# Gate products of all steps ahead of up products, q and k rows two deep in another slot, and the conv norm's product inside the attention of a two-layer hybrid decoder step

### Which function is being tuned?

```
h = rmsnorm(x);  z = h @ w_in                      # 1024 -> 2560: q, k, v, a, gate of 512 columns each
q = rope(rmsnorm(q per sub-head of 64) * q_g);  k = rope(rmsnorm(k per sub-head) * k_g)
u = a * sigmoid(gate)
att  = differential attention, 4 heads of 128 (two softmaxes a head), over the tile's past;
       the 8 sampled tokens attend to 512 paged keys and values each
cnv  = silu(layernorm(depthwise_conv31(u) + b) * ln_g + ln_b)
x += concat(att, cnv) @ w_out
g  = rmsnorm(x); route each token to one of 4 groups, there to 2 of 4 experts
x += sum over its experts of gate * ((silu(g @ w_gate[e]) * (g @ w_up[e])) @ w_down[e])   # 1024 -> 512 -> 1024
```

### What does the change do?

Three parts.

1. In the experts, all gate steps of a unit come first and all up steps after the turning of the hidden rows. The gate steps wait for the gate weights alone. A further 1x1 product and a semaphore `gate_ps` signal the end of gate; SiLU waits for that one, the product with up for both.
2. `qk_rows` becomes two tiles deep and moves, with `qk_sq` and `rope`, from `probs` to ring slot 4, whose gate columns of w_in have been used by then. The wait of `rows_norm` is for the tile two before; the first exponent no longer waits for the stores; the squares no longer wait for the tile before, but the square root behind them waits until its divisors have been used. SP waits for all stores of keys ahead of its first expert loads.
3. `normalise` is split: the reciprocal stays, the product goes in two halves behind `softmax_a` of DVE's items n = 10 and n = 13.

```diff
-        qk_rows = probs[:, 0:2, :]
-        qk_sq = probs[:, 2:4, :]
+        qk_rows = ring[:, 4, 0:4 * AW].rearrange("p (b s n) -> p b s n", b=2, s=2)
+        qk_sq = ring[:, 4, 4 * AW:6 * AW].rearrange("p (s n) -> p s n", s=2)
-        rope = qk_sq[:, 0, :].rearrange("p (s n) -> p s n", s=4)
+        rope = ring[:, 4, 6 * AW:7 * AW].rearrange("p (s n) -> p s n", s=4)
@@ SP, ahead of the expert loads
+                for b in range(2):
+                    sp.wait_ge(k_out[b], 16 * K_OUTS[b] * l + 16 * K_OUTS[b])
+                sp.sem_inc(tick, 1)
@@ PE
-                def gate_up(u, ks):
+                def gate_or_up(u, j, ks=range(KC)):
                     b = u % 2
                     if ks[0] == 0:
-                        pe.wait_ge(xt_ok, l * 2 * UNITS + u * 2 + 2)
+                        if j == 0:
+                            pe.wait_ge(xt_ok, l * 2 * UNITS + u * 2 + 2)
                         for q in places_of(u):
-                            for j in range(2):
-                                landed(q, j)
+                            landed(q, j)
                     for k in ks:
-                        for j in range(2):
-                            for q, rows in zip(places_of(u), halves_of(u)):
...
+                        for q, rows in zip(places_of(u), halves_of(u)):
...
                     if ks[-1] == KC - 1:
                         pe.matmul(bank[7][0:1, 0:1], ones[:, 0:1], ones[:, 0:1], start=True, stop=True)\
-                            .then_inc(gu_ps, 1)
+                            .then_inc(gu_ps if j else gate_ps, 1)
...
                 for k in range(KC):
-                    gate_up(0, range(k, k + 1))
+                    gate_or_up(0, k // 4, range(2 * k % KC, 2 * k % KC + 2))
...
                     if u + 1 < UNITS:
-                        gate_up(u + 1, range(4))
+                        gate_or_up(u + 1, 0)
                     if u + 1 < UNITS:
                         turn_hidden(u)
-                        gate_up(u + 1, range(4, KC))
+                        gate_or_up(u + 1, 1)
@@ ACT
-                    if i >= 1:
-                        act.wait_ge(qsq_read, l * TILES + i)
-                    else:
-                        act.wait_ge(st_ps, l + 1)
...
                     act.drain()
+                    if i >= 1:
+                        act.wait_ge(qk_free, l * TILES + i)
...
-                    if n == 0:
-                        act.wait_ge(k_out, l * 80 + 80)
...
-                act.wait_ge(cn_ok, l + 1)
+                act.wait_ge(cn_ok, l * 2 + 2)
...
-                    act.wait_ge(gu_ps, l * UNITS + u + 1)
+                    act.wait_ge(gate_ps, l * UNITS + u + 1)
@@ DVE
-                    if i >= 1:
-                        v.wait_ge(k_out, l * 80 + 16 * i)
                     if i >= 2:
-                        v.wait_ge(qkt_ps, l * SAMPLE + i - 1)
+                        v.wait_ge(k_out[i % 2], 16 * K_OUTS[i % 2] * l + 16 * (i // 2))
+                    if i >= 3:
+                        v.wait_ge(qkt_ps, l * SAMPLE + i - 2)
...
-                def normalise():
+                def inverse_of_conv():
 
                     v.wait_ge(std_ok, l + 1)
                     v.reciprocal(rs_conv, rs_conv)
-                    v.drain()
-                    tt(conv[:, :, :], conv[:, :, :], rs_conv.unsqueeze(1).to_broadcast([P, CH, TOK]), ALU.mult)\
-                        .then_inc(cn_ok, 1)
+
+                def normalise(two):
+
+                    part = conv[:, two:two + 2, :]
+                    tt(part, part, rs_conv.unsqueeze(1).to_broadcast([P, 2, TOK]), ALU.mult).then_inc(cn_ok, 1)
...
+                    if n == 10 or n == 13:
+                        normalise(0 if n == 10 else 2)
...
                     v.wait_ge(silu_ok, l * UNITS + u + 1)
+                    v.wait_ge(gu_ps, l * UNITS + u + 1)
```

More of the change, by code:

```diff
@@ L65 @@
 MAX_SPILL = 8
+K_OUTS = ((TILES + 1) // 2, TILES // 2)
 SPILL_J = 4
@@ L433, in hybrid_step @@
         xt_ok = sem("xt_ok")
+        gate_ps = sem("gate_ps")
         gu_ps = sem("gu_ps")
@@ L637, in _ @@
             sp.wait_ge(v_out, DEPTH * 80)
-            sp.wait_ge(k_out, DEPTH * 80)
+            for b in range(2):
+                sp.wait_ge(k_out[b], DEPTH * 16 * K_OUTS[b])
         @block.tensor
@@ L734, in turn_qk @@
                         for h in range(HEADS):
-                            mm = turn(bank[5 + j][:, h * P:(h + 1) * P], qk_rows[:, j, h * P:(h + 1) * P], P)
+                            mm = turn(bank[5 + j][:, h * P:(h + 1) * P], qk_rows[:, i % 2, j, h * P:(h + 1) * P], P)
                     mm.then_inc(qkt_ps, 1)
@@ L1014, in landed @@
                     pe.wait_ge(slot_in[s], l * 16 * loads_of(s) + 16 * (load_of(q, j) + 1))
-                def gate_up(u, ks):
+                def gate_or_up(u, j, ks=range(KC)):
                     b = u % 2
                     if ks[0] == 0:
-                        pe.wait_ge(xt_ok, l * 2 * UNITS + u * 2 + 2)
+                        if j == 0:
+                            pe.wait_ge(xt_ok, l * 2 * UNITS + u * 2 + 2)
                         for q in places_of(u):
-                            for j in range(2):
-                                landed(q, j)
+                            landed(q, j)
                     for k in ks:
-                        for j in range(2):
-                            for q, rows in zip(places_of(u), halves_of(u)):
[L1026 to L1030, removed]
+                        for q, rows in zip(places_of(u), halves_of(u)):
+                            s = slot_of(q, j)
+                            mm = pe.matmul(bank[2 + 2 * b + j][rows, :], xe_t[:, b, k, rows],
+                                           slots[s][:, k * F:(k + 1) * F], start=(k == 0), stop=(k == KC - 1))
+                            if k == KC - 1:
+                                mm.then_inc(slot_used[s], 1)
                     if ks[-1] == KC - 1:
                         pe.matmul(bank[7][0:1, 0:1], ones[:, 0:1], ones[:, 0:1], start=True, stop=True)\
-                            .then_inc(gu_ps, 1)
+                            .then_inc(gu_ps if j else gate_ps, 1)
                 def turn_hidden(u):
@@ L1578, in rows_norm @@
                     v.drain()
-                    if i >= 1:
-                        v.wait_ge(k_out, l * 80 + 16 * i)
                     if i >= 2:
-                        v.wait_ge(qkt_ps, l * SAMPLE + i - 1)
+                        v.wait_ge(k_out[i % 2], 16 * K_OUTS[i % 2] * l + 16 * (i // 2))
+                    if i >= 3:
+                        v.wait_ge(qkt_ps, l * SAMPLE + i - 2)
                     for j in range(2):
-                        last = tt(qk_rows[0:n, j, :].rearrange("p (h d) -> p h d", d=HD),
+                        last = tt(qk_rows[0:n, i % 2, j, :].rearrange("p (h d) -> p h d", d=HD),
                                   bank[2 * (i % 2) + j][rows_at(t, j), :].rearrange("p (h d) -> p h d", d=HD),
@@ L1589, in rows_norm @@
                     for j in range(2):
-                        q4 = qk_rows[0:n, j, :].rearrange("p (h d) -> p h d", d=HD)
+                        q4 = qk_rows[0:n, i % 2, j, :].rearrange("p (h d) -> p h d", d=HD)
                         tt(q4, q4, head_rows[0:n, j:j + 1, :].to_broadcast([n, SUBS, HD]), ALU.mult)
                     v.drain()
-                    both = qk_rows[0:n, :, :].rearrange("p s (h d) -> p (s h) d", d=HD)
+                    both = qk_rows[0:n, i % 2, :, :].rearrange("p s (h d) -> p (s h) d", d=HD)
                     x1, x2 = both[:, :, 0:ROT], both[:, :, ROT:2 * ROT]
@@ L1679, in _ @@
                 score_sums(5)
-                normalise()
+                inverse_of_conv()
                 def softmax_a(n):
```

10 lines of the change are left out of this document (4 added, 6 removed).

### What does the profiler show before the change?

One profiled execution on the slowest core, in us unless ns is written; L12 is line 12 of the kernel. 1 busy time (PEld: TensorE's weight loads), 2 busy tenths in 40 slices (PEclk: granted clock), 3 DMA queues, 4 the chain that ended last, 5 costly groups with the idle time before them and its releaser, 6 DMA issues.

```text
span 1510.0 us, 15202 instructions
## 1 busy us (share of the span) xinstructions
PE 1304.7 (86%) x4730; PEld 632.1 (42%) x4730; DVE 631.5 (42%) x1272; ACT 230.9 (15%) x740; POOL 152.3 (10%) x79
## 2 busy tenths in 40 slices
PE   5999975889679999999569999657994899999993
PEld 3544433445333443444245444344453444444441
DVE  4579986532461110111046799866325511111100
ACT  2011323321100000000110123232301000000000
POOL 0002240000010111110100022400000001101001
PEclk9999996799889999999869999868997899999997
DMA  9501333375274998998870022324833759999973
GB/s 303 201 1 55 94 91 111 92 263 217 100 276 175 342 387 325 386 386 327 278 248 0 1 77 86 101 88 126 303 145 122 291 190 366 385 324 384 391 263 92
DMA packets 102125, 316.81 MB, mean 210 GB/s; under 512 B 10552, under 2 KB 11122, under 8 KB 101980
## 3 DMA queue, kind: packets, MB, share of 16 engines
q1 hardware_dynamic: 88576, 276.91, 49.4%
q0 software_dynamic: 8000, 24.26, 6.9%
q10 hardware_dynamic: 5468, 14.64, 2.6%
HBM read 292.75 MB, written 31.74 MB: 215 GB/s over the span
## 4 chain that ended last, share of the span: by engine, by line
PE 55%; DVE 18%; DMA 12%; DVEq 7%; issue 4%; SPq 1%; ACT 0%; POOLq 0%; POOL 0%; ACTq 0%
PE pair L1027 11%; PE pair L1054 9%; PE bank L1027 9%; PE pair L686 8%; PE pair L932 8%; DMA w_last<-in_w_up 6%; DVE conv L1568 4%; PE bank L645 3%; DVEq L1570 3%; DVE probs L1456 2%; DMA x_rows<-qk_t,rows_g 2%; DVE sc_dec L1629 2%; DVE conv L1552 1%; DMA ring<-in_w_up 1%; PE pair L805 1%
## 5 line engine op out<-in xcount | busy, mean ns | idle before, releaser
L1027 PE MATMUL pair<-ring,probs 128*128 128x512 f32 (+1 forms) x384 | 169.3, 629 | 9.5 <-DMA w_last<-in_w_up 7.3
L1456 DVE TENSOR_TENSOR probs<-bank,vec_g 128x512 f32<-128x512 f32 x52 | 33.5, 685 | 314.2 <-PE bank L645 314.2
L1027 PE MATMUL bank<-ring,probs 128*128 128x512 f32 (+1 forms) x352 | 147.2, 613 | 1.7 <-DMA w_last<-in_w_up 1.2
L686 PE MATMUL pair<-feat,ring 128*128 128x512 f32 x256 | 141.9, 648 | 0.9 <-DVE feat L1456 0.9
L717 PE MATMUL pair<-ring,feat 128*128 128x512 f32 (+1 forms) x320 | 135.2, 595 | 1.6 <-ACT v_rows L1194 1.6
L1054 PE MATMUL pair<-ring,v_rows 128*128 128x512 f32 (+1 forms) x320 | 126.9, 594 | 1.9 <-DVE qk_t L2012 1.9
L1390 POOL TENSOR_TENSOR w_last<-x 128x2048 f32<-128x2048 f32 x16 | 73.7, 4624 | 381.9 <-ACT x L1229 275.4
L1568 DVE SCALAR_TENSOR_TENSOR conv<-u_t,conv_w,conv 128x512 f32<-128x512 f32 x120 | 105.4, 919 | 5.2 <-issue 0.9
L1417 POOL DMA_INDIRECT x_rows<-qk_t,rows_g x32 | 49.6, 1550 | 520.6 <-DVE qk_t L2012 470.0
L1552 DVE SCALAR_TENSOR_TENSOR conv<-u_t,conv_w,conv 128x512 f32<-128x512 f32 x120 | 90.2, 751 | 17.2 <-issue 13.2
L1027 PEld LDWEIGHTS pair<-ring,probs 128*128 128x128 f32 (+1 forms) x384 | 61.7, 180 | 79.1 <-issue 71.3
(11 more groups left out here) (270 smaller groups left out, 1604.2 us busy)
## 6 DMA issues: line engine op xcount, KB each, us to landing
ring<-in_w_gate SPq DMA_DIRECT2D x24, 2048.0 KB, 21.1
ring<-in_w_up SPq DMA_DIRECT2D x22, 2048.0 KB, 21.6
ring<-in_w_down SPq DMA_DIRECT2D x20, 2048.0 KB, 12.9
ring<-in_w_in SPq DMA_DIRECT2D x10, 2048.0 KB, 14.5
x<-in_cache_k SPq DMA_DIRECT2D x64, 256.0 KB, 3.0
x<-in_cache_v SPq DMA_DIRECT2D x64, 256.0 KB, 2.9
feat<-in_w_down SPq DMA_DIRECT2D x8, 2048.0 KB, 21.1
w_last<-in_w_gate SPq DMA_DIRECT2D x6, 2048.0 KB, 15.9
```

The costliest lines, as they stand in the source:

```text
L686: pe.matmul(main[:, :], w, feat[:, k, 0:SEQ], start=(k == 0), stop=(k == KC - 1))
L1027: mm = pe.matmul(bank[2 + 2 * b + j][rows, :], xe_t[:, b, k, rows], slots[s][:, k * F:(k + 1) * F], start=(k == 0), stop=(k == KC - 1))
L1456: return v.tensor_tensor(out, in0, in1, op)
```

### How long did it take before?

| what | value |
|---|---|
| median of 3 runs | 1511.77 us (1511.41 to 1515.68) |
| profiled execution | 1512.05 us |
| its span, first to last instruction | 1510.0 us |
| mean granted clock of PE | 0.92 |
| busy: PE, DVE, ACT, POOL | 1304.7, 631.5, 230.9, 152.3 us |
| DMA | 316.81 MB |

### Did it help?

The kernel now needs 1.6% less time.

The changed kernel takes **1487.86 us** (median; 1485.61 to 1489.26) against 1512.35 for the kernel before (1511.41 to 1515.68): ratio 0.9837, 95% interval 0.9816 to 0.9858. The forecast was 1491.0, range 1485 to 1502. The profiled execution took 1486.89 us, its span is 1485.0, so 25.0 us of span are gone where the forecast had 21.0.

The account below looks back on a forecast made before the run. PE was taken to set the pace in the experts and DVE to be the chain before the attention. Gains of 10.3 (experts) and 10.7 us (conv product), 21.0 off 1512.05, gave 1491 us, range 1485 to 1502.

Parts of the forecast that it names:

- the marker: Experts: one added 1x1 product per unit signals gate, 24 on PE's chain at 0.12 us each, +2.9 us.
- the gaps: Experts: PE's waits for up weights before gate products vanish with gate steps first, -9.0 us over both layers.
- Rival (b): Experts: loads set the pace, unit 6's gap returns at units 7 to 11 with its clock loss; 1504.3 us, 10%.
- the slow pieces: Experts: pieces right behind unit 6's gap run slow because the clock fell there; without the gap, -4.2 us.
- one bank for a half: Experts: products writing one bank for a whole half instead of by turns cost 0, upper end 12.5 us.
- Rivals (d) and (e): Experts: paired unit's two experts no longer overlap, +84, 1575 us, 2%; 15 ns more a piece is real, 1503.6 us, 5%.
- DVE's idle: Before the attention: removing DVE's 2.17 us wait before the fifth tile gains 0, as POOL holds the products behind it.
- Rival (a): Before the attention: DVE's two products run beside POOL, so two-deep rows gain 4.3 us more; 1486.7 us, 6%.
- the other waits: Before the attention: removing the squares' wait and the first exponent's wait for the last store ends no idle, 0.
- The halves: Inside the attention: the two conv product halves, 1.2 us each, stay hidden, 0, upper end 4.8 us.
- rival (c): Inside the attention: both halves of the conv product land on the chain, +4.8 us; 1495.9 us, 12%.
- The clock: Attention: where PE's granted clock rises leaves 2 to 3 us a layer uncertain.

Follow-up runs that it names:

- wait_all: The changed kernel, but a unit's gate step waits for both the gate and up loads of its experts; 1497.71 us.
- no_marker: The changed kernel without the new 1x1 product, SiLU waiting for the end of up again; 1482.15 us, ratio 0.9790.
- half_left_out: The changed kernel with the two conv products inside the attention cut from 520 columns to 8, output wrong; 1488.50 us, ratio 0.9835.
- c_only: The kernel before with only the conv product moved into the attention in halves; 1498.51 us, ratio 0.9895.
- before_exp_later: The kernel before with five idle exponents a layer added ahead of the first real one on ACT; 1512.26 us, ratio 0.9999.
- before_load_early: The kernel before with two ACT waits swapped, the store's now ahead of the first maximum's; 1506.10 us, ratio 0.9949.
- a_only: The kernel before with only the gate steps put first, including the new 1x1 product; 1506.13 us, ratio 0.9954.
- b_and_c: The changed kernel with the gate-first order undone, keeping the two-deep rows and the split normalise; 1496.77 us, ratio 0.9887.
- keep_store_wait: The changed kernel with the wait for the rows' store put back ahead of the first exponent on ACT; 1487.59 us.

### Why was the prediction right, and where it was not?

**The place of each gain** was right. The experts and the head are shorter, the attention between them is not. The median came out 3 us below the forecast and inside the range, but that is in part luck: the marker was priced 2.7 us too low, and 6 us that no term of the forecast has went the other way. By terms:

- *Part 1, the gaps (-9.0) and what would take their place (nothing).* Right. All five gaps are gone, unit 11 waits for no load, and wait_all brings the large ones and 9.4 us back by a wait alone. Rival (b), the gap coming back as a wait for a load with its clock loss, is out. Its mechanism is nearer than "both fit, by 2 and 4 us" says, though: the margin was worked out at unit 11 and not at unit 7, and at unit 7 of layer 1 a wait for gate weights does appear, 0.38 us in no_marker and 0.21 in half_left_out. That was one of the forecast's signs of being wrong, at a size that changes nothing.
- *Part 1, the slow pieces (-4.2).* Right for the two profiles compared: between the down steps they differ by 8.5 us, and -8.9 of gaps, -4.2, and +5.0 for the markers there make -8.1. But it is not a price of the gap as such. I read "because the clock fell in the gap" from two cases; c_only and before_exp_later keep the gap of layer 1 without slow pieces behind it, and get 1.1 us of new wait at unit 7 in their place.
- *Part 1, the marker (+2.9).* The step that failed in size: "The one that there is stands on the chain with 0.12 us" took the marker's own time and not what it does to its neighbours. By spacing it is 0.27 in a unit of one expert and 0.12 in a paired one, 5.6 us in all (5.7 to 7 by the medians), where the forecast had 2.9. It was also avoidable, as no_marker shows.
- *Part 1, SiLU's earlier start (0) and one bank for a half (0).* Right: no_marker starts SiLU late and loses nothing, a paired unit's half still takes 7.02 us, and the chain has a single unit's two halves at 7.06 and 6.87 us, as it has them in before (1269.17 and 1276.67):

```profile
487.53 7.06 PE bank L1031 x16
495.30 6.87 PE bank L1031 x16
```

Rivals (d) and (e) are out.
- *Part 2, DVE's idle (0).* Right, by the very row that the forecast named: 3.88 us in place of 1.92. Rival (a) is out: the 2.17 us were never to be had.
- *Part 2, the other waits.* "End no idle of an engine that I could find: 0" is the step that failed in kind. The wait ahead of the first exponent ended no idle, but with it gone the table load stood ahead of the first maximum and not behind it. Alone the part is worth 3.5 us of the head, and before_load_early gives 2.7 of them by swapping two lines. In the whole change only 0.8 is left of it, because POOL holds the combining step anyway, and so the error was small.
- *Part 3 (-5.35 a layer).* Right, measured 5.54 alone. That the two parts make 5.9 together is the 0.8 above.
- *The halves (0).* Right; rival (c) is out, by half_left_out.
- *The clock (2 to 3 us a layer either way).* I named it for the attention, where it did nothing between these two kernels (-0.1). I didn't name it for the experts. Of the 13.2 us there, the terms have 7.6 (-9.0, -4.2 and +5.6). Most of the rest is the piece from the first gate piece to the first down step, 3.7 us shorter in two layers; it scatters by as much among kernels with one order of the products, and goes with the granted clock, so I put it down to that. The experts stretch has a mean of 1070.6 us in the five kernels that have the old order and another head, against 1075.2 in before's two profiles, and of 1063.4 in five kernels with the new order. How much came with the shifted head and how much with part 1 can't be parted: a_only has part 1 with before's head and is 10.6 us shorter in this stretch, b_and_c has the head without part 1 and is 4.7 shorter.

The sum again: forecast -21.0; marker +2.7, head -1.1, experts beyond the terms and small rests -5.8: -25.2, from 1512.05 to 1486.89.

The Trainium skill's page "SBUF — State Buffer" (section "Who interferes with whom") lets some forms of tensor_scalar be held by POOL too, and I took the one-element scaling for one of them. The trace after has it: the one-element scaling at 226.70 took 0.27 us while POOL ran to 228.75. So this form was not held, and the 0.9 us by which the forecast's rule would have made the gain smaller did not appear. Its rule for products of two SBUF inputs agrees with 1.84, 3.88 and 5.54 us.

What stays open: why the clock falls at the places it does. In the two profiles of before it falls at the same places of the experts. In the two of the changed kernel it does not: the piece from the first gate piece to the first down step of layer 0 is 41.7 us in one and 43.5 in the other. It moved in the one profile with work shifted by 1.3 us; no run shows which shift would be a good one, and one or two profiles a kernel don't show how often a place is hit. Open too is why the load followed the store's wait in keep_store_wait and the maximum's in before.

### What carries over to other kernels?

Price an inserted instruction in a dense stream by the distance between its neighbours with and without it, not by its own row; here 0.12 us was 0.27 in some places and 0.12 in others. Before counting a wait on ACT as free, look where the table load stands relative to it: swapping two waits brought it forward in one kernel here, but the order of the lines alone did not foretell its place, so look at the trace after the edit. And before a few us are credited to an edit, cut the span into stretches: a stretch that the edit doesn't touch and that changed makes the clock the first suspect, and agreement of two profiles of one kernel doesn't rule it out.

### What was not expected of the hardware?

- ACT's table load of 1.28 us came between two waits, behind the one and ahead of the other. Swapping two lines changed which, and the kernel was 7.7 us of 1514 faster, 2.7 of it on the chain; in another kernel the load followed the wait written second.
- The places where PE's granted clock falls can agree between two profiles of one kernel (8.36 and 8.22 us for the same 16 pieces of layer 1 of before) and differ in a kernel whose only change is 1.4 us of idle exponents earlier (6.87), or between two profiles of one kernel (41.7 and 43.5 us for one piece of the changed kernel's layer 0).
- With PE at the upper clock throughout, a stretch of 267.52 us repeated to the hundredth in four profiles of three kernels, in both layers.
- A one-element tensor_scalar on DVE ran in 0.27 us beside POOL's 9 us pair, while the two-input step behind it was held for 1.84.
